# First layer's input handed over by features and loaded in pieces, with the first weights split piece by piece

## The diff under test

The host hands `x` over transposed, by features. It is loaded in 8 pieces of 256 KB straight into `x`; the transposes and the copies out of the banks go. The first weights come in three pieces (columns 0 to 511, 512 to 1023, 1024 to 2047 of each row, that is 2, 2 and 4 of the 8 feature tiles), each split on its own. The 8 gains come first in a tiny DMA of their own; constants and the other vectors come behind unit 1. ScalarE makes all `hH` tiles, then the high part of unit 1, and only then the squares, then the high part of unit 2 and the root. VectorE sums the squares alone, behind the low part of unit 1. TensorE makes the sums at the second tile of unit 1 (k = 0) rather than the first (k = 3), and the spread of the inverses at k = 3 of it rather than k = 0. ScalarE begins with a square root of one column.

```diff
@@ -36,6 +36,7 @@
 EPS = 1e-6
 NEG = -1e30
 FAR = 384
+PIECES = ((0, 512), (512, 1024), (1024, 2048))
 SPLIT_K = 5
 LAMBDA_INIT = 0.8 - 0.6 * float(np.exp(-0.3))
 SLOT = 2048
@@ -404,13 +405,35 @@
                 sp.dma_start(raw[s][:, 0:w].unsqueeze(1),
                              dram[name].rearrange("u p c -> p u c")[:, bass.ds(j, 1), :]).then_inc(w_in[s], 16)
 
-            load("even_in", 0, 0, 0)
-            for dst, src in [(xin[:], "x"), (const[:], "const"), (vec[:], "vec")]:
-                sp.dma_start(dst, dram[src]).then_inc(*tick(f"loaded_{src}", f"in.{src}", 16))
+            def first_weights(j):
+
+                cols = slice(*PIECES[j])
+                ins = sp.dma_start(raw[0][:, cols], dram["even_in"][0, :, cols])
+                if j == 2:
+                    ins.then_inc(w_in[0], 16)
+                else:
+                    ins.then_inc(*tick(f"first_loaded{j}", f"in.first{j}", 16))
+
+            def features(k):
+                sp.dma_start(x[:, k, :], dram["x"][:, k, :]).then_inc(*tick(f"loaded_x{k}", f"in.x{k}", 16))
+
+            sp.dma_start(vec[:, 0:8], dram["vec"][:, 0:8]).then_inc(*tick("loaded_gain", "in.gain", 16))
+            first_weights(0)
+            features(0)
+            features(1)
+            first_weights(1)
+            features(2)
+            features(3)
+            first_weights(2)
+            for k in range(4, KT):
+                features(k)
+            load("even_in", 1, 1, 1)
+            sp.dma_start(const[:], dram["const"]).then_inc(*tick("loaded_const", "in.const", 16))
+            sp.dma_start(vec[:, 8:], dram["vec"][:, 8:]).then_inc(*tick("loaded_vec", "in.vec", 16))
             for name, units, _w in STREAMS:
                 n0 = UNIT0[name]
                 if name.startswith("even_") and name != "even_out":
-                    for j in range(1 if n0 == 0 else 0, units):
+                    for j in range(2 if n0 == 0 else 0, units):
                         n = n0 + j
                         if n >= 2:
                             sp.wait_ge(w_split, n - 1)
@@ -591,19 +614,17 @@
             def pre_within(tag):
 
                 def within(tl, k):
-                    if tl == 0 and k == 3 and tag != "mlp2":
+                    if tl == 1 and k == 0 and tag != "mlp2":
+                        pe.wait_ge(*at("in.const"))
                         token_sums(tag, f"{tag}.ss")
-                    if (tl, k) == ((0, 2) if tag == "mlp2" else (1, 0)):
+                    if (tl, k) == ((0, 2) if tag == "mlp2" else (1, 3)):
                         spread(tag)
                 return within
 
             def first_of(tag):
 
-                if tag == "mlp2":
-                    first_unit(0, lambda k: pe.wait_ge(*at(f"dn_out.u{k % 4}", k // 4)),
-                               lambda k: token_sums(tag, "dn_out.tile3.ss", looped("dn_out", 2) - 1) if k == KT - 1 else None)
-                else:
-                    first_unit(0, lambda k: pe.wait_ge(*at(f"{tag}.u{k}")), None)
+                first_unit(0, lambda k: pe.wait_ge(*at(f"dn_out.u{k % 4}", k // 4)),
+                           lambda k: token_sums(tag, "dn_out.tile3.ss", looped("dn_out", 2) - 1) if k == KT - 1 else None)
 
             pairwise = ("ffn_pre0", "ffn_pre1")
 
@@ -778,18 +799,14 @@
                     if gate_slot(h) == t:
                         gate_spread(h)
 
-            pe.wait_ge(*at("in.x"))
-            pe.wait_ge(*at("in.const"))
-            for k in range(KT):
-                if k >= 4:
-                    pe.wait_ge(*at(f"x0.{k - 4}"))
-                for t in range(TT):
-                    last = nc.tensor.transpose(bank[2 + k % 4][:, t * P:(t + 1) * P], xin[:, t, k * P:(k + 1) * P], ident)
-                last.then_inc(*tick("input_pe", f"x0.turned{k}"))
-
-
-            pe.wait_ge(w_split, 1)
-            first_of("mix_pre0")
+            def first_ready(k):
+
+                if k in (0, 2):
+                    pe.wait_ge(*at(f"first.lo{k // 2}"))
+                if k == 4:
+                    pe.wait_ge(w_split, 1)
+                pe.wait_ge(*at(f"mix_pre0.u{k}"))
+            first_unit(0, first_ready, None)
             pe.wait_ge(w_split, 2)
             unit_tiles(1, KT, hH, hL, 2, within=pre_within("mix_pre0"))
             for t in range(32, 9 * 16):
@@ -1305,14 +1322,33 @@
                 else:
                     hi_half(n, f)
 
-            def pre(tag, ready):
+            def input_norm():
+
+                def first_hi(j):
+                    cols = slice(*PIECES[j])
+                    if j == 2:
+                        act.wait_ge(w_in[0], 16)
+                    else:
+                        act.wait_ge(*at(f"in.first{j}"))
+                    ins = a(wH[0][:, cols], raw[0][:, cols], ACT.Copy)
+                    if j == 2:
+                        ins.then_inc(w_hi, 1)
+                    else:
+                        ins.then_inc(*tick("first_act", f"first.hi{j}"))
 
                 for k in range(KT):
-                    ready(k)
-                    a(hH[:, k, :], x[:, k, :], ACT.Copy, scale=v(tag, k)).then_inc(*tick("norm_act", f"{tag}.hi{k}"))
-                    a(y[:, k, :], x[:, k, :], ACT.Square).then_inc(*tick("squares_act", f"{tag}.sq{k}"))
+                    if k in (0, 2, 4):
+                        first_hi(k // 2)
+                    act.wait_ge(*at(f"in.x{k}"))
+                    if k == 0:
+                        act.wait_ge(*at("in.gain"))
+                    a(hH[:, k, :], x[:, k, :], ACT.Copy, scale=v("mix_pre0", k)).then_inc(*tick("norm_act", f"mix_pre0.hi{k}"))
                 hi(1, 0, 1)
-                root(tag, KT, DM).then_inc(*tick("norm_act", f"{tag}.root"))
+                for k in range(KT):
+                    a(y[:, k, :], x[:, k, :], ACT.Square).then_inc(*tick("squares_act", f"mix_pre0.sq{k}"))
+                act.wait_ge(mm_done, 2)
+                hi(2, 1, 0)
+                root("mix_pre0", KT, DM).then_inc(*tick("norm_act", "mix_pre0.root"))
 
             def half_out(name, down, l, f):
 
@@ -1472,18 +1508,17 @@
                         hi_next(name, i, a_, per=4, last=last and a_ == 3)
                         tile_out(name, i, a_, mode, t0)
 
-            hi(0, 0, 0)
             act.wait_ge(*at("in.eps"))
+            a(small[:, 61:62], eps, ACT.Sqrt)
+            input_norm()
+            act.wait_ge(*at("in.const"))
             act.wait_ge(*at("in.vec"))
-            pre("mix_pre0", lambda k: act.wait_ge(*at(f"x0.{k}")))
             a(identR, ident, ACT.Copy)
             a(maskR, window[:, FAR:], ACT.Copy)
 
 
             act.dma_start(rope[:], dram["rope"]).then_inc(*tick("loaded_rope", "in.rope", 16))
 
-            act.wait_ge(mm_done, 2)
-            hi(2, 1, 0)
             act.wait_ge(*at("gate.min"))
             gate_log = prob[0:H, 0, 0:512]
             a(gate_log, misc[0:H, :], ACT.Abs, bias=v("b_forget")[0:H, :]).then_inc(*tick("gate_act", "gate.abs"))
@@ -2029,13 +2064,6 @@
                 last.then_inc(*tick("norm_dve", f"{tag}.ss"))
                 inverse_kept(tag, name)
 
-            def last_squares(tag):
-
-                dve.wait_ge(*at(f"{tag}.sq{KT - 1}"))
-                chain(tt(ss[:], y[:, KT - 2, :], y[:, KT - 1, :], ALU.add), "norm_dve", f"{tag}.last_squares")
-                dve.wait_ge(*at(f"{tag}.first_squares"))
-                tt(ss[:], ss[:], y[:, 0, :], ALU.add).then_inc(*tick("norm_dve", f"{tag}.ss"))
-
             def clear_sums(name):
                 for q in range(4):
                     last = nc.vector.memset(ss[:, q * P:(q + 1) * P], 0.0)
@@ -2115,17 +2143,35 @@
                         tile_out(name, i, a_, mode, t0)
 
             nc.vector.memset(eps, EPS).then_inc(*tick("norm_dve", "in.eps"))
-            lo(0, 0)
+            def first_lo(j):
+
+                cols = slice(*PIECES[j])
+                if j == 2:
+                    dve.wait_ge(w_hi, 1)
+                else:
+                    dve.wait_ge(*at(f"first.hi{j}"))
+                ins = tt(wL[0][:, cols], raw[0][:, cols], wH[0][:, cols].bitcast(F32), ALU.subtract)
+                if j == 2:
+                    ins.then_inc(w_split, 1)
+                else:
+                    ins.then_inc(*tick("first_dve", f"first.lo{j}"))
+
+            for k in range(KT):
+                if k in (0, 2, 4):
+                    first_lo(k // 2)
+                if k == 0:
+                    dve.wait_ge(*at("in.gain"))
+                dve.wait_ge(*at(f"in.x{k}"))
+                lo_pre("mix_pre0", k)
+            lo(1, 1)
+            for k in range(1, KT):
+                dve.wait_ge(*at(f"mix_pre0.sq{k}"))
+                last = tt(ss[:], y[:, 0, :] if k == 1 else ss[:], y[:, k, :], ALU.add)
+                if k < KT - 1:
+                    chain(last, "norm_dve", f"mix_pre0.squares{k}")
+            last.then_inc(*tick("norm_dve", "mix_pre0.ss"))
             dve.wait_ge(*at("in.vec"))
             dve.wait_ge(*at("in.const"))
```

(23 more changed lines are left out.)

## What the kernel has to compute

```python
x = ...                                # (1, 512, 1024)
def _rms_norm(x, g):
    xf = x.astype(jnp.float32)
    y = xf * lax.rsqrt(jnp.mean(xf * xf, axis=-1, keepdims=True) + RMS_EPS)
    return (y * g.astype(jnp.float32)).astype(x.dtype)
h = _rms_norm(x, norm_mix_pre)         # first norm
h @ even_w_in                          # 1024 -> 9 units of 256 columns here
...
```

## Baseline

| what | value |
|---|---|
| median of 3 runs | 2037.89 us |
| profiled execution: time, span | 2036.56 us, 2034.7 us |
| PE busy | 1997.4 us (98%) |
| DVE, ACT, POOL busy | 1151.8, 821.3, 11.3 us |
| chain that ended last | PE 88%, DVE 6%, ACT 3%, issue 1%, DMA 1% |
| wait of the first transposes for a DMA | 11.7 us |
| all waits of PEld for `hL` until 45 us | 1.7 us in 4 |
| one 128x512 operation of the norm: ACT `hH`, ACT square, DVE copy | 0.71, 0.61, 0.68 us |
| issue of a DMA on the SyncE queue | 0.40 to 0.43 us |
| DMA of a 1 MB unit, issue to landing, undisturbed | 4.9 us |

### Profiler output for the unedited kernel

How to read it: one execution, slowest core, us unless ns; L and a number is a source line. 1 busy time by engine, 2 the same in 40 slices (tenths; PEclk the granted TensorE clock), 3 DMA queues, 4 the chain that set the end, 5 groups by cost and what they waited for, 6 DMA issues and landing times.

```text
span 2034.7 us, 29929 instructions
## 1 busy us (share of the span) xinstructions
PE 1997.4 (98%) x11881; PEld 1611.0 (79%) x11881; DVE 1151.8 (57%) x1892; ACT 821.3 (40%) x1284; POOL 11.3 (1%) x11
## 2 busy tenths in 40 slices
PE   7999899999999999999999999999999999999998
PEld 6777588888888887788888888777777578888887
DVE  6555557543555766657643655776666565424532
ACT  5456554332333454444333333543443432212222
POOL 1000000000000000000000000000000000000000
PEclk9999999999999999999999999999999999999999
DMA  4212022222223212122223224111111123322221
GB/s 169 80 48 79 34 83 83 98 93 99 103 79 129 68 42 67 61 101 83 98 78 114 101 75 144 42 43 43 63 43 43 42 83 104 104 88 99 102 84 62
DMA packets 25408, 165.58 MB, mean 81 GB/s; under 512 B 2896, under 2 KB 3024, under 8 KB 9040
## 3 DMA queue, kind: packets, MB, share of 16 engines
q1 hardware_dynamic: 24432, 162.21, 23.2%
q10 hardware_dynamic: 864, 1.78, 0.3%
HBM read 160.83 MB, written 2.10 MB: 80 GB/s over the span
## 4 chain that ended last, share of the span: by engine, by line
PE 88%; DVE 6%; ACT 3%; issue 1%; DMA 1%; SPq 0%; DVEq 0%; ACTq 0%
PE bank L448 25%; PE bank L450 24%; PE bank L449 23%; PE bank L1102 2%; PE bank L719 1%; PE bank L926 1%; PE bank L746 1%; ACT hH L1253 1%; PE bank L950 1%; ACT wH L1253 1%; DVE hL L1972 1%; PE bank L497 1%; PE bank L735 1%; PE bank L1191 1%; PE bank L670 1%
## 5 line engine op out<-in xcount | busy, mean ns | idle before, releaser
L448 PE MATMUL bank<-hH,wH 128*128 128x512 f32 x1368 | 551.9, 403 | 0.1
L450 PE MATMUL bank<-hH,wL 128*128 128x512 f32 x1368 | 533.2, 390 | 0.0
L449 PE MATMUL bank<-hL,wH 128*128 128x512 f32 x1368 | 532.4, 389 | 0.0
L1253 ACT ACTIVATE wH<-raw 128x2048 fp32r<-128x2048 f32 (+2 forms) x196 | 293.4, 1508 | 115.1 <-PE bank L450 104.7
L448 PEld LDWEIGHTS bank<-hH,wH 128*128 128x128 f32 x1368 | 257.4, 188 | 67.0 <-issue 12.5
L1883 DVE TENSOR_TENSOR wL<-raw,wH 128x2048 fp32r<-128x2048 f32 x98 | 224.3, 2289 | 135.3 <-ACT wH L1253 135.3
L450 PEld LDWEIGHTS bank<-hH,wL 128*128 128x128 f32 x1368 | 257.3, 188 | 54.8
L449 PEld LDWEIGHTS bank<-hL,wH 128*128 128x128 f32 x1368 | 257.7, 188 | 46.2
L449 PE MATMUL bank<-mL,wH 128*128 128x512 f32 x592 | 229.4, 388 | 0.0
L450 PE MATMUL bank<-mH,wL 128*128 128x512 f32 x592 | 229.4, 388 | 0.0
L448 PE MATMUL bank<-mH,wH 128*128 128x512 f32 x592 | 229.4, 388 | 0.0
(11 more groups left out here) (341 smaller groups left out, 2844.0 us busy)
## 6 DMA issues: line engine op xcount, KB each, us to landing
raw<-in_ffn_up SPq DMA_DIRECT2D x44, 1024.0 KB, 4.9
raw<-in_mlp_up SPq DMA_DIRECT2D x16, 1024.0 KB, 4.9
raw<-in_mlp_down SPq DMA_DIRECT2D x16, 1024.0 KB, 4.9
raw<-in_ffn_down SPq DMA_DIRECT2D x16, 768.0 KB, 4.2
raw<-in_odd_in SPq DMA_DIRECT2D x12, 1024.0 KB, 4.9
raw<-in_dn_qkv SPq DMA_DIRECT2D x12, 1024.0 KB, 4.9
raw<-in_ffn_down SPq DMA_DIRECT2D x16, 640.0 KB, 3.8
raw<-in_even_in SPq DMA_DIRECT2D x9, 1024.0 KB, 5.0
```

The source lines that it names most:

```text
L448: mm(out, a, c, start=first, stop=False, skip_group_check=joined)
L449: mm(out, a, d, start=False, stop=False, skip_group_check=joined)
L450: return mm(out, b, c, start=False, stop=last, skip_group_check=joined)
L1253: return nc.scalar.activation(out, in_, func, **kw)
```

## Measured

New time over old: 0.9954, so close to no change.

The changed kernel takes 2027.57 us (median of 5 runs, 2026.57 to 2029.0) beside 2037.89 us (5 runs, 2035.67 to 2039.72): 10.3 us less, a ratio of 0.9954 with a 95% interval of 0.9944 to 0.9965, that is 7.1 to 11.4 us. The profiled executions have spans of 2024.8 us and 2034.7 us.

The account below looks back on a forecast made before the run. TensorE, busy 98% of the span, was taken as the bound. First product at 6.3 us, 11.0 us of matmuls, 2 us cold start and 0.5 us waits put unit 1 9.5 us earlier: 2037.9 - 9.5 = 2028.4 us, range 2025.2 to 2032.5 us.

Parts of the forecast that it names:

- The mechanism forecast: At the kernel's head: TensorE bounds the kernel, so starting the second unit 9.5 us earlier moves the end as much.
- That the lead would last: After the second unit's start: nothing later pays the 9.5 us back, since TensorE is full there.
- The first product: Start of TensorE's first unit: near 6.3 us instead of 16.91 us, needing only gains, 256 KB of weights and 256 KB of input.
- two operations of 0.7 us: Between the third issue's landing, by about 4.7 us, and TensorE's start at about 6.3 us: two operations of 128x512.
- The slow start: In unit 0 on TensorE: 2 us added for a cold start, the slow stretch now falling on matmuls.
- The 0.5 us allowed for waits within the first unit: In unit 0: 0.5 us of waits for pieces, with the unit ending at about 19.8 us.
- The landing of the second unit's weights: Unit 1, 4 MB deep in the queue: landed by about 14.7 us, ready at 19.0 us after 1.9 and 2.3 us of splitting.
- its own 2.4 us fixed and 418 GB/s: For the first 1 MB of DMA, issued at 0.75 us, used at 5.66 us: 2.5 us transfer at 418 GB/s, 2.4 us fixed.
- The start of the second unit: On TensorE after unit 0: near 19.7 us instead of 29.2 us, 9.5 us less.

## Afterwards

### Why the prediction was right, and where it was off

The forecast was 2028.4 us, 9.5 us less than before, in a range of 2025.2 to 2032.5 us. The measured time is 2027.57 us, 10.3 us less (7.1 to 11.4 us). The gain has one main cause: TensorE starts the second unit of weights 8.4 us earlier, at 20.77 us instead of 29.18 us, and it hardly pauses in the rest of the kernel (98% busy), so that lead reaches the end. The mechanism forecast is the one measured; that the time came within 0.8 us of the forecast is in part luck, as the stage gained 1.1 us less than forecast and its terms were off both ways.

**That the lead would last** held. It was 8.33 us at 41 us and 8.54 us at 642 us. The other 1.5 us of the spans' difference (9.9 us) come from stretches at half pace that fall on other work in each execution: one at 642 to 646 us took 1.5 us from the changed kernel's execution, one over the last sums and transposes lengthened the end of the execution before by 0.8 us and 1.4 us (the transposes took 2.4 us longer, and 1.0 us of that was made up behind them), and some 0.6 us lie in smaller ones between.

**The first product** was forecast for 6.3 us and came at 7.34 us. The prediction had the weights in use at 4.7 us (measured: 4.93 us), and then two operations of 0.7 us. There are three in a row, two on ScalarE (the high part of the weights, 0.63 us, then that of the input, 0.72 us) and one on VectorE (the low part of the input, 0.75 us). This step was wrong: one operation was left out, and with the 0.2 us of the weights the first product came 1 us late.

**The slow start** was forecast at 2 us, from the transposes before, 6 and then 12 in a microsecond. Eight products ran at the slow pace, most of them 0.43 us apart instead of 0.23 us, and cost 1.8 us: nine intervals from 7.34 to 11.20 us took 3.86 us, where nine of 0.229 us take 2.06 us. The 0.5 us allowed for waits within the first unit did not occur; its last product started at 19.86 us, so TensorE was ready for the second unit at 20.1 us, 0.3 us later than forecast. The granted clock stood at 1.00 in the rows of this stretch and of the transposes, though the pace was that of the lower level, 1.2 GHz, since 512 columns in 0.427 us (five intervals from 7.90 to 10.03 us) are 1.2 per ns; TensorE had done nothing before it. This agrees with the Trainium skill, "TensorE: Matmul & The Clock Gate", section "What's actually happening", by which an idle array starts at half rate. The prediction treated this time as part of the path, and it is hardly that: with zeros multiplied ahead, so that all products ran at full pace, TensorE waited 1.25 us more for a piece of weights, the second unit started 0.3 us earlier, and the ratio was 0.9949 (0.9929 to 0.9968) against 0.9954.

**The landing of the second unit's weights** is the term that was off most. Forecast: landed at 14.7 us, split by 19.0 us, so that TensorE would be the last to be ready. Measured: split from 16.47 us on, ready after 20.7 us, the last of all. The prediction does not say how 14.7 us comes about: its own 2.4 us fixed and 418 GB/s, from the first issue at 0.75 us, give 13.2 us for 4 MB, so it held 1.5 us that it does not name. The DMAs moved only 300 GB/s between 5 and 11 us, which at 418 GB/s costs some 1.7 us (an estimate). With the input in four pieces instead of eight it was 371 GB/s and the split began at 15.28 us. With the first weights in one piece, the same 256 KB pieces of the input moved at 387 to 432 GB/s from 7 to 11 us, so it is not the 256 KB alone; what in the mix of small pieces lowers the rate stays open. The Trainium skill, "DMA: Bandwidth & Descriptors", section "Bandwidth", tells to batch DMAs to 1 MiB or more for 75% of peak or better. The 300 GB/s of the mixed pieces against 410 GB/s of the large transfers before go the same way, the 387 to 432 GB/s of the pieces of input do not; here the measurement decides.

The start of the second unit thus was forecast at 19.7 us and came at 20.77 us, a gain of 8.4 us instead of 9.5 us in this stage. The medians differ by 10.3 us; the 1.9 us above the stage's gain lie within the interval (7.1 to 11.4 us), and nothing here shows that they come from the change.

**Which part carries the gain** the prediction did not divide. The runs do. Handing the input over by features alone, with all loads and splits in the old order, starts the second unit at 27.76 us, 1.4 us earlier, and changes no time that can be measured (ratio 1.0001, 0.9991 to 1.001), although it takes 5.3 us of transposes off TensorE. The gains then still land at 12.4 us, so the first product starts only 2.7 us earlier, and the slow first stretch, which the transposes had taken before, now falls on twelve products: the first unit takes 13.6 us instead of 12.3 us. The second unit's weights, split by 26.4 us, would have allowed no more than another 1.4 us. With everything but the weights in pieces, the second unit starts at 25.67 us (another 2.1 us), and with the first weights in pieces too at 20.77 us (another 4.9 us; the ratio went from 0.9978 to 0.9954, which is 4.9 us too, known to some 3 us). The place of the squares is worth 0.76 us in the trace and nothing that shows in the time. So loading and splitting the first weights piece by piece is more than half of the 8.4 us, because 1 MB in one piece costs 6.9 us to be at hand and then 4.2 us of splitting before the first product.

### What to carry to other kernels

At the head of a kernel that is bound by one engine, order the bytes by first use and cut the first operands small, down to what the first product needs; find what sets the start of the second stage, for the first stage's length is only a bound on it. Taking work off the bound engine there brings little until the loads and splits around it are moved as well: here 5.3 us of transposes taken off alone started the second stage 1.4 us earlier. Many small pieces can lower the rate of the queue (300 GB/s here against 410 GB/s), so reckon the landing of the last byte with a measured rate of such a mix, and stop cutting where that becomes the limit.

### What the hardware showed that was not expected

TensorE runs at half pace in short stretches that recur at the same places of the work, but not in every profile. No kernel here was profiled twice, so that the kernels' small differences play a part is not excluded. After the idle time of 1.1 to 1.5 us ahead of the sums near 642 us there was such a stretch in four profiles (the changed kernel, granted clock 0.86 over 12 us; squares in the old place; 34 products of zeros; four pieces) and none in the other four; with 14 products of zeros there was none, though the idle time was longer (1.45 us against 1.11 us in the changed kernel). At about 1265 us it showed only with the input by features alone and with the weights in one piece, and in the same two again at about 1330 us: there TensorE had been idle for 3.13 us ahead of a group of sums, against 1.80 to 1.84 us in the other six, and the granted clock from 1330 to 1335 us was 0.54 and 0.50. The lead over the kernel before fell there by some 3 us in both. The last 32 transposes took 3.69 us in three profiles and 5.16 to 6.43 us in the other five, from the same program text. Each stretch costs 1 to 3 us, as much as repeated runs of one kernel differ by, so a part of a change worth 1 us is to be read from the stage's own trace.

Nor is the number of slow products at the start the same in all profiles: eight in the changed kernel, twelve with the squares in their old place, though both begin at 7.3 us and TensorE's work is the same. The Trainium skill, "TensorE: Matmul & The Clock Gate", section "What's actually happening", calls this number variable from run to run; these two traces agree with it.
